# One kernel, one change: the pooling branch placed between the attention's steps, and two sets of rotary buffers

### What is the reference?

```python
h = x * (1.0 + sc1) + sh1
q, k, v, p = split(h @ w_in)                  # 512 | 128 | 128 | 512 columns
# latent tokens only: q, k = axial_rope(q), axial_rope(k)
# rotate: xa * cos + concat(-x2, x1) * sin
attn = softmax([sink, q k^T * scale + bias]) v
# context queries see the 256 keys of their sequence; latent queries see
# |i-j| <= 128 in their own sequence and 256 cached context keys
cs = pad(cumsum(p))                           # per channel group, over positions
total = cs[end] - cs[start]                   # windows of 2, 4, 8, 16 positions
d = total / (end - start) - p
pool = einsum('btgc,gcd->btgd', d, w_pool) * pool_scale
mix = concat(attn, pool) @ w_out
x = LayerNorm(alpha * x + g1 * mix)
x = LayerNorm(alpha * x + g2 * ConvFFN(x * (1 + sc2) + sh2))
```

### What was edited?

1. The pooling branch leaves stage A. Its projection is cut into pieces of 512 tokens (three for each of the four channel groups, each in two halves of four products), which stand between the steps of stage B, as do the window sums on VectorE, one or two operations to a step, and the pooling maps. All of it uses PSUM bank 2. The context tokens get an input tile of their own (p32P), and the padding is written once for each layer.
2. The rotary part alternates between two pairs of buffers (the second pair lies over sB, the two scratch tiles over sA). The product with the cosines is issued ahead of the wait for the rotation.
3. The sums of attention take three PSUM banks in turn in place of two pairs, and there are five buffers for the exponentials in place of three. The output of attention is written over its own queries in qT in place of hT.
4. In layer 0 the eight remaining products of the modulation move from stage A to stage B as well, and the coefficients that need them are computed after stage B.

```diff
 HALF_PAIRS = (14, 8)
+ACC = (0, 1, 3)
...
-        units = [('q', 0, 'P'), ('q', 1, 'P'), ('k', 0, 'P'), ('kvp', 0, 'P'), ('k', 0, 'S'),
-                 ('p', 0, 'S'), ('q', 0, 'S'), ('p', 0, 'P'), ('q', 1, 'S'), ('p', 1, 'S'), ('q', 2, 'S'),
-                 ('p', 1, 'P'), ('q', 3, 'S'), ('p', 2, 'S'), ('p', 2, 'P'), ('p', 3, 'S'), ('p', 3, 'P'), ('vs', 0, 'S')]
-        if l == 0:
-            for i, pc in enumerate(range(4, 12)):
-                units.insert(5 + 2 * i, ('mod', pc, ''))
...
-                self.fill(('mod', 0, c), pinned)
-                self.mods[0, c] = self.slot()
-                self.used(('mod', 0, c))
-                seq.append((kind, c, sg, 0, None))
-            elif k == 0 or (k == 3 and (kind == 'p' or (kind in 'qk' and sg == 'S'))):
+        for k, n, (kind, c, sg) in skewed(units, 3):
+            if k == 0 or (k == 2 and kind in 'qk' and sg == 'S'):
...
+                self.used(*((n, l) for n, u in (('wq', ('q', 3, 'S')), ('wkv', ('vs', 0, 'S'))) if k == 0 and u == (kind, c, sg)))
+            elif k == 1:
                 seq.append((kind, c, sg, k, None))
         self.A.append(seq)
-        pinned -= pin
+        pinned -= {self.at['wq', l], self.at['wkv', l]}
...
+        self.B.append(self.attention(l, units, pinned))
+        pinned.discard(self.at['wpp', l])
         for h in range(2):
             self.fill(('wo', l, h), pinned)
...
+    def attention(self, l, units, pinned):
...
+        pieces = [(g, i) for g in (3, 2, 1, 0) for i in range(3)]
+        extra, wins, taken = {}, {}, set()
+        def put(step, what):
+            while step in taken:
+                step += 1
+            taken.add(step)
+            extra.setdefault(step, []).append(what)
+            return step
+        free = 0
+        pools = []
+        for n, (g, i) in enumerate(pieces):
+            at = int(3.5 * n)
+            put(at, ('proj', g, i, 0))
+            done = put(at + 1, ('proj', g, i, 1)) + 2
+            if i == 1:
+                continue
+            sg = 'P' if i == 0 else 'S'
+            step = max(done, free)
+            for w in range(g + 3):
+                wins.setdefault(step, []).append((g, sg, w))
+                if sg == 'S' or w % 2 == 1 or w == g + 2:
+                    step += 1
+            free = step
+            pools.append((step, g, (0,) if i == 0 else (1, 2)))
+        for step, g, those in pools:
+            for i in those:
+                step = put(step, ('pool', g, i)) + 1
+        if l == 0:
+            for n, pc in enumerate(range(4, 12)):
+                put(6 + 5 * n, ('mod', 0, pc))
+        out = []
+        total = len(units)
+        last_step = max([total + 5, max(extra) + 1, max(wins)])
+        for t in range(last_step + 1):
+            for x in extra.get(t - 1, []):
+                if x[0] in ('proj', 'pool') and x[-1] != 0 or x[0] == 'pool':
+                    out.append(('evict', x))
+            if t < total:
+                out.append(('score', (t, units[t])))
+            if 0 <= t - 2 < total:
+                out.append(('value', (t - 2, units[t - 2])))
+            if 0 <= t - 3 < total and units[t - 3][2]:
+                out.append(('norm', (t - 3, units[t - 3])))
+            if 0 <= t - 4 < total and units[t - 4][2]:
+                out.append(('turn', (t - 4, units[t - 4])))
+            if 0 <= t - 5 < total and units[t - 5][2]:
+                out.append(('copy', (t - 5, units[t - 5])))
+            for x in wins.get(t, []):
+                out.append(('win', x))
+            for x in extra.get(t, []):
+                out.append(('extra', x))
+                if x[0] == 'mod':
+                    self.fill(('mod', 0, x[2]), pinned)
+                    self.mods[0, x[2]] = 1
+                    self.used(('mod', 0, x[2]))
+                elif x == ('proj', 0, 2, 1):
+                    self.used(('wpp', l))
+        return out
...
+        p32P = carve(544, F32)
         sA = carve(1040, F32)
         sB = carve(1040, F32)
-        dTt = [carve(512, BF16) for _ in range(2)]
-        q32 = [carve(512, F32) for _ in range(2)]
-        t1 = carve(512, F32)
+        dTt = [carve(256, BF16), carve(512, BF16)]
+        q0at = cur[0]
+        q32 = [[carve(512, F32), carve(512, F32)], [sB[:, 0:512], sB[:, 512:1024]]]
+        t1 = [sA[:, 0:512], sA[:, 512:1024]]
         PT = [carve(512, BF16, (2, 512)) for _ in range(3)]
+        PT += [U[:, q0at + i * 512:q0at + (i + 1) * 512].bitcast(BF16).rearrange("p (a b) -> p a b", a=2) for i in range(2)]
         kvst = U[:, cur[0] - 1536:cur[0] - 512].rearrange("p (a b) -> p a b", a=4)
...
+        def acc_bank(q0, kvh):
+            return ACC[(2 * (q0 // 128) + kvh) % 3]
+        def rope_set(kind, c):
+            return 0 if kind == 'k' else (c + 1) % 2
...
+                for j, (kvh, kind, kb, mi, first, last) in enumerate(blocks):
+                    acc = acc_bank(q0, kvh)
+                    if first:
+                        claim((acc,), (S.attn, (l, q0, 1)) if kvh else (S.anorm, (l, q0)))
+                    vals = vcb[:, kb, :] if kind == 'C' else Vb[:, (4 if kind == 'S' else 0) + kb, :]
+                    for h in range(4):
+                        m = e.op.matmul(ps[:, acc, h * 66:h * 66 + 65], PT[un % 5][:, j, h * 128:(h + 1) * 128],
+                                        vals[:, kvh * 66:kvh * 66 + 65], first and h == 0, last and h == 3)
+                m.then_inc(*S.pv.up((l, un)))
...
+            def pool_proj(l, g, i, half):
+                wpp = rw(('wpp', l))
+                if half == 0:
+                    claim((2,), (S.evict, (l, 'p', g, i)))
+                    ringed(('wpp', l))
+                for kk in range(4 * half, 4 * half + 4):
+                    m = e.op.matmul(ps[:, 2, :], wpp[:, kk, g * 128:(g + 1) * 128], hT[:, kk, i * 512:(i + 1) * 512], kk == 0, kk == 7)
+                if half:
+                    m.then_inc(*S.proj.up((l, 'p', g, i)))
+            def pool_map(l, g, i):
+                claim((2,), (S.poolT, (l, g, i)))
+                e.wait_ge(wpsem[l % 2], l)
+                e.wait_ge(S.win, (l, g, 'S' if i else 'P', 'd'))
+                src = dTt[0] if i == 0 else dTt[1][:, (i - 1) * 512:i * 512]
+                e.op.matmul(ps[:, 2, :], wpool[l % 2][:, g, :], src, True, True).then_inc(*S.poolmm.up((l, g, i)))
...
-                        lambda k, a, b: hT[:, k, a:b] if k < 4 else poolT[:, k - 4, a:b], ready)
+                        lambda k, a, b: qT[:, k, a:b] if k < 4 else poolT[:, k - 4, a:b], ready)
...
                         if kind in 'qk' and sg == 'S':
-                            if (l, kind, c) != (l, 'k', 0):
-                                e.wait_ge(S.rope, (l, 'k', 0, 1, 2) if c == 0 else (l, 'q', c - 1, 1, 2))
-                            e.op.copy(q32[0], ps[:, 2 * s, :])
-                            e.op.copy(q32[1], ps[:, 2 * s + 1, :]).then_inc(*S.evict.up((l, kind, c, sg)))
+                            n = rope_set(kind, c)
+                            if kind == 'q' and c:
+                                e.wait_ge(S.rope, (l, 'k', 0, 1, 2) if c == 1 else (l, 'q', c - 2, 1, 2))
+                            e.op.copy(q32[n][0], ps[:, 2 * s, :])
+                            e.op.copy(q32[n][1], ps[:, 2 * s + 1, :]).then_inc(*S.evict.up((l, kind, c, sg)))
...
+            def pool_in(l, g, i):
+                e.wait_ge(S.proj, (l, 'p', g, i))
+                e.wait_ge(S.pads, l)
+                if g < 3:
+                    e.wait_ge(S.win, (l, g + 1, 'S' if i else 'P', 'd'))
+                if i == 0:
+                    e.op.copy(p32P.rearrange("p (a b) -> p a b", a=2)[:, :, 8:264], ps[:, 2, :].rearrange("p (a b) -> p a b", a=2)).then_inc(*S.evict.up((l, 'p', g, i)))
+                else:
+                    e.op.copy(p32[:, 8 + (i - 1) * 512:8 + i * 512], ps[:, 2, :]).then_inc(*S.evict.up((l, 'p', g, i)))
+            def pool_out(l, g, i):
...
+                e.wait_ge(S.poolmm, (l, g, i))
+                e.op.activation(poolT[:, g, i * 512:(i + 1) * 512], ps[:, 2, :], AF.Identity, scale=vcol(V_PSC + l * 4 + g)).then_inc(*S.poolT.up((l, g, i)))
 
...
-                for k, n, (un, (q0, blocks, last_unit)) in plan.B[l]:
-                    if k == 1:
+                for c in range(4):
+                    e.wait_ge(S.rope, (l, 'q', c, 1, 2))
+                for what, args in plan.B[l]:
+                    if what == 'evict' and args[0] == 'proj':
+                        pool_in(l, args[1], args[2])
...
-                        if un >= 3:
-                            e.wait_ge(S.pv, (l, un - 3))
-                        e.op.activation(PT[un % 3][:, 0:ng, :], ps[:, 2 * sl:2 * sl + ng, :], AF.Exp, scale=SCALE).then_inc(*S.prob.up((l, un)))
+                        if un >= 5:
+                            e.wait_ge(S.pv, (l, un - 5))
```

(185 more changed lines are left out.)

95 lines of the change are left out of this document (17 added, 78 removed).

### What does the profiler show before the change?

One profiled execution on the slowest core, in us unless ns is written; L12 is line 12 of the kernel. 1 busy time (PEld: TensorE's weight loads), 2 busy tenths in 40 slices (PEclk: granted clock), 3 DMA queues, 4 the chain that ended last, 5 costly groups with the idle time before them and its releaser, 6 DMA issues.

```text
span 2689.1 us, 35693 instructions; the slowest of 8 cores (2685.3 to 2689.1 us)
## 1 busy us (share of the span) xinstructions
PE 2230.0 (83%) x12544; PEld 1026.7 (38%) x12544; DVE 1503.1 (56%) x2166; ACT 1177.5 (44%) x1522; POOL 640.9 (24%) x526
## 2 busy tenths in 40 slices
PE   2467799999776889999877778999978688999985
PEld 1234344444333434444332433444423343444431
DVE  0353577447555368726565447753755636772655
ACT  1117655214633665503461656431454366550352
POOL 1000243214220044302250015320423004430223
PEclk9788999999988989999988899999998899999997
DMA  9750046445022015445320102644512201222202
GB/s 176 158 100 12 1 75 112 73 74 105 5 42 48 1 32 94 89 76 92 60 43 16 33 1 48 114 85 77 97 24 43 48 1 29 49 42 49 46 6 89
DMA packets 35215, 158.84 MB, mean 59 GB/s; under 512 B 5600, under 2 KB 10976, under 8 KB 20192
## 3 DMA queue, kind: packets, MB, share of 16 engines
q0 software_dynamic: 23200, 140.03, 29.7%
q1 hardware_dynamic: 11840, 16.53, 1.9%
HBM read 288.18 MB, written 8.39 MB: 110 GB/s over the span
## 4 chain that ended last, share of the span: by engine, by line
PE 64%; DVE 13%; ACT 12%; issue 6%; DMA 2%; SPq 1%; POOL 1%; DVEq 0%; ACTq 0%; POOLq 0%
PE ps L550 37%; PE ps L688 8%; PE ps L719 5%; PE ps L723 5%; ACT U L811 4%; DVE xT L1094 2%; ACT ysq L847 2%; ACT ybf L846 2%; PE ps L644 2%; DMA xT<-x_in 2%; PE ps L678 2%; DVE U L986 2%; DVE xT L1061 1%; PE ps L679 1%; DVE U L959 1%
## 5 line engine op out<-in xcount | busy, mean ns | idle before, releaser
L550 PE MATMUL ps<-hT,ring 128*128 128x512 bf16 x3552 | 829.1, 393 | 111.3 <-ACT U L774 42.8
L550 PEld LDWEIGHTS ps<-hT,ring 128*128 128x128 bf16 x3552 | 354.9, 101 | 569.2 <-issue 185.2
L1117 DVE SCALAR_TENSOR_TENSOR U<-ps,vecs,U 128x510 f32<-128x510 f32 (+1 forms) x352 | 355.8, 1011 | 193.0 <-ACT U L877 132.8
L495 POOL TENSOR_TENSOR U<-U 128x512 bf16<-128x512 f32 (+1 forms) x176 | 319.0, 1812 | 558.4 <-ACT U L861 483.9
L504 POOL TENSOR_SCALAR xT<-xT,vecs 128x512 f32<-128x512 f32 x192 | 236.0, 1233 | 738.3 <-ACT hT L833 675.2
L877 ACT ACTIVATE U<-ps,vecs 128x512 f32<-128x512 f32 (+1 forms) x176 | 174.3, 990 | 521.6 <-PE ps L719 364.3
L1119 DVE SCALAR_TENSOR_TENSOR U<-ps,vecs,U 128x510 f32<-128x510 f32 (+1 forms) x352 | 357.5, 1016 | 38.1 <-DVE U L1117 1.8
L550 PE MATMUL ps<-U,ring 128*128 128x512 bf16 x1344 | 299.7, 386 | 16.9 <-POOL U L495 16.9
L688 PE MATMUL ps<-U,ring 128*128 128x512 bf16 x1152 | 300.3, 401 | 5.0 <-DVE modsT L913 3.8
L1094 DVE SCALAR_TENSOR_TENSOR xT<-ps,coef,xT 128x512 f32<-128x512 f32 x192 | 143.6, 749 | 217.2 <-PE ps L688 215.2
L882 ACT ACTIVATE U<-ps,vecs 128x512 f32<-128x512 f32 (+1 forms) x176 | 174.1, 989 | 199.0 <-PE ps L550 129.9
(11 more groups left out here) (107 smaller groups left out, 1949.5 us busy)
## 6 DMA issues: line engine op xcount, KB each, us to landing
ring<-w_mod POOLq DMA_DIRECT2D x48, 1024.0 KB, 10.3
ring<-w_up POOLq DMA_DIRECT2D x44, 1024.0 KB, 10.6
ring<-w_dn POOLq DMA_DIRECT2D x16, 896.0 KB, 9.4
ring<-w_out POOLq DMA_DIRECT2D x8, 1024.0 KB, 12.0
ring<-w_dn POOLq DMA_DIRECT2D x8, 1024.0 KB, 10.7
xT<-x_in SPq DMA_DIRECT2D x6, 1024.0 KB, 47.7
y<-xT SPq DMA_DIRECT2D x24, 256.0 KB, 2.1
ring<-w_q POOLq DMA_DIRECT2D x4, 1024.0 KB, 15.1
```

The source lines that it names most:

```text
L495: e.op.tensor_tensor(mT[:, j if j < 14 else j - 14, c0:c0 + n], ta[:, 0:n], tg[:, 0:n], ALU.mult).then_inc(*S.gated.up((l, j, sg)))
L550: m = e.op.matmul(ps[:, 2 * s + h, :], lhs[k], rhs(k, c0 + h * 512, c0 + (h + 1) * 512), k == 0, k == len(lhs) - 1)
L1117: e.op.scalar_tensor_tensor(tv[:, :, 1:L], sv[:, :, 0:L - 1], vcol(cw), tv[:, :, 1:L], ALU.mult, ALU.add).then_inc(*S.conv.up((l, j, sg, a ...
```

### How fast was the old version?

| what | value |
| --- | --- |
| time of the kernel, median | 2692.39 us |
| time of the profiled execution | 2690.82 us |
| its span | 2689.1 us |
| TensorE (PE) busy | 2230.0 us, 83% of the span |
| VectorE (DVE) busy | 1503.1 us, 56% |
| ScalarE (ACT) busy | 1177.5 us, 44% |
| GpSimd (POOL) busy | 640.9 us, 24% |
| granted TensorE clock, mean of the slowest core | 0.938 of full |
| chain of waits, share of the span | PE 64%, DVE 13%, ACT 12%, issue 6%, DMA 2% |
| mean traffic of the queues | 59 GB/s |

### What was predicted before the run?

It took stage A to be bound by a rotary latency loop and B by TensorE and ScalarE; A gives back 53 us, B grows by 25, some 28 a layer, four layers 112: 2692 - 112 = 2580 us, between 2545 and 2635.

### Did it help?

Change in run time: -5.7%.

The change makes the kernel faster: the ratio of after to before is 0.943, with a 95% interval from 0.941 to 0.945. With the 2692 us of before that is about 2539 us, 153 us less.

A forecast was written before the change was run, and what follows sets the result against it.

The forecast's parts named there:

- stage A was bound by the loop and not by an engine: Stage A: projection, rotation, rotary arithmetic and the single buffer pair follow one another, 13.1 us per query unit, TensorE working 5.30 + 1.73.
- Stage A after, 40 us: Latent part of layer 1's stage A, 93 us before, was to take about 40 us, giving back 53 us.
- 18 + 9 + 4 us: Stage A after: 80 products left at 0.22 us, 18 us; five rotations, 9 us; small value products, about 4 us.
- 8 us for the last rotary part and its waits: End of stage A after: the last rotary part and its waits were to add about 8 us.
- Stage B, 57 + 25 = 82 us: Layer 1's stage B: 108 added products of 0.22 us, 24 us, with hardly any TensorE room; put at 82 us.
- Layer 0 "alike": Layer 0 was to save some 28 us like the others, the modulation's products moving within the same span.
- The rival, a lockstep in B that costs 45 us: Stage B: bank 2, evictions ahead of exponentials and delayed norms cost 45 us, not 25; 8 us a layer left, 2660 us.
- The sum: Whole kernel: some 28 us off each layer's 150 us, four layers 112 us, so 2692 - 112 = 2580 us.
- the full clock: Products left in stage A were counted at 0.22 us each, the time at full TensorE clock.

### Why was the prediction right in direction and its gain too small?

The forecast was 2580 us, from 2545 to 2635; the kernel takes 2539 us, below that range. Here stage A is the stretch from a layer's first latent projection to the end of the last rotation, where the first score starts, and stage B the one from there to the output projection. Main cause of the outcome: in stage A of layer 1 TensorE stood idle for 29 of 93 us behind two chains of small dependent steps, and the change removes both. One is the rotary loop through a single pair of buffers, 13.1 us for a query unit of which TensorE worked 7.0; the other is the pooling's chain of evictions and window sums through one input tile. Stage A of layer 1 fell from 93.2 to 31.4 us, stage B grew from 57.3 to 81.6 us. Of the 37.5 us that both gave back, 27.5 are idle time of TensorE and about 10 are busy time, which the same products saved at a higher granted clock. With all of the change but the rotary part the layer took 132.2 us, with the rotary part changed alone 129.8 us, with both 113.0 us, of 150.5 before. Whether the third bank and the two added exponential buffers have a share in the first of these was not tried.

- **That stage A was bound by the loop and not by an engine: right.** TensorE is now busy for 32.6 of 33.2 us there, and a query unit takes its 3.45 us of projection and 1.72 us of rotation.
- **Stage A after, 40 us: too long by 8.6 us. This step failed.** The forecast added up 18 + 9 + 4 us for TensorE's projections, rotations and value products, which came out, 31.4 us, and 8 us for the last rotary part and its waits, which was the mistake: this term measured next to nothing in A. The value products stand between the last two rotations, and the context queries' scores, which need no rotary part, start as the last rotation ends. What is left of the tail lies inside B, where TensorE waits 0.7 us for a rotary product and 0.9 us for an exponential. In layers 1 to 3 the term is worth about 26 us.
- **Stage B, 57 + 25 = 82 us: right in size, in part by luck.** It is 81.6 us in layer 1, the tail included. The reasoning was that TensorE had hardly any room there, read from ten microseconds in which it was 91% busy. Over the whole of B it had been busy for 46.1 of 57.3 us, so 11.2 us were idle; with the added products busy time rose to 68.5 us, and the idle time did not shrink but rose to 13.1 us. And with 72 of the added products left out (15.6 us), B fell by only 8.7 us. What else holds B back is open: ScalarE, the one bank of the pooling, or the order of the steps.
- **Layer 0 "alike", 28 us less as in the others: mis-sized by 17 us. This step failed too.** It gave back 45 us: 169.4 us before (94.32 to 263.72), 124.3 us after (93.74 to 218.04). Before, the modulation's products and the pooling's windows stood inside the rotary loop, so that a unit took 16 to 18 us there and not 13.1 (from the rotation at 122.60 to the one at 138.63 it is 16.0). The chain of the kernel before shows one such round (L543 modulation, L979 to L1002 windows):

```profile
122.60 2.14 PE ps L618 x4
...
130.33 0.73 DVE U L979
131.43 0.70 DVE U L1002
132.27 0.38 PE ps L611
132.64 0.82 PE ps L543 x32
133.47 5.16 PE ps L550 x16
138.63 1.73 PE ps L618 x4
```

  The forecast took the new place of the modulation's products for free. With them put back into the short stage A, layer 0 took 24.5 us longer, as TensorE waited 10.8 and 11.3 us for two of their tiles.
- **The rival, a lockstep in B that costs 45 us: did not come.** B grew by 24.3 us, with TensorE 92 to 96% busy in each ten microseconds of its middle (770 to 820 us).
- **The sum.** The forecast had four times 28 us. Layer 0 gave 45 us, layer 1 37.5, layer 2 39.6 (1404.46 to 1554.85 became 1325.22 to 1436.05) and layer 3 36.2 (148.8 us, 2048.34 to 2197.14, became 112.6 us, 1931.66 to 2044.24). Together that is 158 us in place of 112. The rest of each layer, no term of the forecast, took about 2 us of it back: from the start of the output projection in layer 1 to the next stage A it takes 496.3 us in place of 494.4. Its first eight products took 3.09 us in place of 1.74, at a granted clock of 0.54 in place of 1.00.

TensorE's clock was no term of the prediction, though the full clock was assumed for the products left in A. It gave part of the gain: granted 0.85 in stage A before, with TensorE idle for a third, and 0.95 after. Sixteen products of a query unit took 5.30 us before (795.11 to 800.40, granted 0.68) and 3.45 us after (726.42 to 729.88, granted 1.00). The Trainium skill, page "TensorE: Matmul & The Clock Gate", Part 1 on the clock gate, says that the throttled state is the default and that activity releases it. The trace agrees: in stages A and B of layer 1 together the busy time of the same products fell from 109.9 to 99.8 us as the gaps closed.

### What carries over to other kernels?

Where a stage has a period far above every engine's work in it, look for the buffer or PSUM slot that closes the loop, and then for the chain that will end last once it is open; here each of the two alone was worth about half. In a chain of rotary arithmetic, the operation that does not need the rotated product belongs ahead of the wait: that and a second scratch tile together brought 12 of 17 us, the second pair of buffers only 4. A stage that is made short loses what it had hidden: in the 111 us of layer 0's old stage A no product waited for a tile of the modulation, and with the same loads in the short one TensorE waited 22 us, so they have to move with the work.

### What did the hardware show that was not expected?

A wait in a loop can be paid twice on TensorE. With the pooling moved and the rotary part as before, three stretches of one round of the loop (start and end, length, then busy us and instructions of PE, PEld, DVE, ACT and POOL, the granted clock, the DMA share and GB/s):

```profile
756.00:758.00 2.00, 1.82 (x9) 0.61 (x7) 1.73 (x3) 0.00 (x0) 0.00 (x0) 1.00 0.00 0
758.00:760.40 2.40, 0.00 (x0) 0.00 (x0) 1.04 (x2) 1.07 (x2) 0.00 (x0) 1.00 0.00 0
760.40:764.00 3.60, 3.55 (x5) 1.27 (x6) 0.00 (x0) 0.00 (x0) 0.00 (x0) 0.54 0.00 0
```

TensorE ran nothing in the 2.4 us from 758.0 to 760.4, and behind that gap the granted clock is 0.54, that is mostly the lower of its two levels (1.2 in place of 2.4 GHz): the rotation of 1.72 us took 3.52 us. So a gap of 2.4 us cost 1.8 us more. The rounds beside it agree: a gap of 4.1 us stood ahead of a rotation of 3.42 us (granted 0.58), one of 2.5 us ahead of a rotation of 2.87 us (granted 0.66). With one pair of buffers and the cosines ahead the gap was about half a microsecond, the granted clock stayed at 1.00, and the rotation took 1.97 us.
